# Key norms of six cached pages, computed among the first loads instead of in the decode loop

## The diff under test

For the first six pages of the first sequence, the latents and w_uk are also loaded at the start, ahead of x (w_uk, page 0 and 1) and between the first modulation weights (pages 2 to 5). There they are turned, split, multiplied and squared, and their sums are kept in `nsE`. In decode these six pages multiply only the 16 query columns; `nsE` is copied into the sums. GpSimd takes the first eight taps of the first channel block. The spreading of the softmax sums is issued by SyncE instead of ScalarE, GpSimd's second scaling of the heads comes after the first sequence's maxima, and the splits of the first gate weights move to later pages. The broadcast of the gains moves ahead of FFN 1's first product, and VectorE's clearing of three banks goes.

```diff
-TAPS_FIRST = (2, 3, 3, 0, 2, 3, 0, 3, 3, 0, 3, 3, 0, 2, 2, 2)
-GATE_PAGES = (3, 6, 9, 12)
+TAPS_FIRST = (1, 1, 1, 1, 1, 1, 3, 0, 3, 0, 3, 3, 0, 3, 0, 2)
+GATE_PAGES = (7, 9, 12, 14)
+EARLY = 6
+POOL_TAPS = 8
...
 # SyncE
+            wuk_v = x["w_uk"].rearrange("(k p) h d -> p k (h d)", p=P)
+            for c in range(2):
+                sp.dma_start(wukE[:, :, 512 * c:512 * c + 512], wuk_v[:, :, 512 * c:512 * c + 512]
+                             ).then_inc(kv2_in[6 + c], 16)
...
+            sp.wait_ge(in_wuk, 16)
+            early_pages(range(2))
             sp.dma_start(xrow[:, :, :], ...).then_inc(in_x, 16)
...
                     for half in range(2):
                         ada_load(2 * half)
+                        if half == 0:
+                            early_pages(range(2, EARLY))
                         ada_load(2 * half + 1)
...
 # GpSimd
+            early_taps()
             pool.wait_ge(o_sb, 4)
             heads_scaled(0)
-            heads_scaled(1)
             for b in range(NB):
...
+                if b == 0:
+                    heads_scaled(1)
...
 # ScalarE
+            early_hi(2)
+            early_sq(1)
+            early_hi(3)
             root(0, 3)
+            early_sq(2)
+            act.wait_ge(vec_ps, 1)
+            f(vecT[:, :], PS[:, 3, 272:272 + V_N], ACT.Copy).then_inc(vec_sb, 1)
+            for p in range(4, EARLY - 1):
+                early_hi(p)
             hi(0, 0, SLOT)
...
+            early_sq(3)
+            for p in range(4, EARLY - 1):
+                early_sq(p)
             hi(0, 1, SLOT)
             shifted(0, 0)
+            if EARLY > 4:
+                early_hi(EARLY - 1)
...
-                f(S[:, s, n, :], PS[:, b0 + bank, c:c + H], ACT.Copy)
+                i_ = f(S[:, s, n, :], PS[:, b0 + bank, c:c + H], ACT.Copy)
+                if first and n < EARLY:
+                    i_.then_inc(knsq_done, 1)
+                    return
...
 # VectorE
+                    v.tensor_copy(nsum[:, 0, 0:EARLY, :], nsE[:, :, :])
...
-                t = 0
+                t = POOL_TAPS if first else 0
...
-                    if n > 0:
+                    if first and n <= EARLY:
+                        pass
+                    elif n > 0:
                         page_sum(pg - 1, n - 1, s)
...
 # TensorE
+            def early_keys(p):
+
+                pe.wait_ge(kTEL_done, p + 3)
+                for c in range(2):
+                    if p > 0:
+                        pe.wait_ge(sqE_done, 2 * p + c - 1)
+                    for kt in range(2):
+                        a = slice(P * kt, P * kt + P)
+                        k = slice(512 * c, 512 * c + 512)
+                        i_ = product(PS[:, 6 + c, :], (kTEH[:, p % 2, a], kTEL[:, p % 2, a]),
+                                     (wukEH[:, kt, k], wukEL[:, kt, k]), kt == 0, kt == 1)
+                    i_.then_inc(knE_ps, 1)
+
+            early_turn(0)
+            early_turn(1)
+            early_keys(0)
             pe.wait_ge(in_x, 32)
...
+            early_turn(2)
+            early_keys(1)
+            early_turn(3)
+            early_keys(2)
             pe.wait_ge(csil_done, 1)
-            pe.wait_ge(ada_zero, 3)
             pe.wait_ge(x_sb, KT)
             early_squares(0, 3)
             mod_rows(0)
...
+            for p in range(4, EARLY - 1):
+                early_turn(p)
+            early_keys(3)
             mod_rows(1)
-            pe.wait_ge(root_done, 1)
+            for p in range(4, EARLY - 1):
+                early_keys(p)
             pe.wait_ge(mod_turned, 2)
...
                             if half == m == 0:
                                 mod_rows(2)
+                                if EARLY > 4:
+                                    early_turn(EARLY - 1)
                         if half == 0:
                             pe.wait_ge(in_row, 32)
+                            if EARLY > 4:
+                                early_keys(EARLY - 1)
...
-                for c0, c1, bank, at in KEYS[sq]:
+                for c0, c1, bank, at in [(0, H, 0, 0)] if first and n < EARLY else KEYS[sq]:
```

More of the change, by code:

```diff
@@ L226, in decoder_layer @@
         o = X
+        E0 = X + 24320
+        wukEH = sb("wukEH", [P, 2, D], F32R, at=E0)
+        wukEL = sb("wukEL", [P, 2, D], F32R, at=E0 + 8192)
+        kvE = sb("kvE", [P, EARLY, KL], at=E0 + 16384)
+        kTEH = sb("kTEH", [P, 2, KL], F32R, at=E0 + 22528)
+        kTEL = sb("kTEL", [P, 2, KL], F32R, at=E0 + 24576)
+        wukE = sb("wukE", [P, 2, D], at=base[0] - (base[0] - 50304))
+        sqE = sb("sqE", [P, 2, 2, 512], at=W + 16896)
+        nsE = sb("nsE", [P, EARLY, H], at=226240)
         lat = sb("lat", [P, NT, LAT], at=o)
@@ L319, in decoder_layer @@
         memz = sem("memz")
+        kTE_ps, kTEH_done, kTEL_done, knE_ps, sqE_done, nsE_done = map(
+            sem, ["kTE_ps", "kTEH_done", "kTEL_done", "knE_ps", "sqE_done", "nsE_done"])
         vec_ps, gain_ps, x_ps, st_ps = map(sem, ["vec_ps", "gain_ps", "x_ps", "st_ps"])
@@ L429, in page, with early_pages @@
                 return sp.value_load(table[0:1, ds(p, 1)], min_val=0, max_val=x["cache_kv_latent"].shape[0] - 1)
+            def early_pages(pages):
+                for p in pages:
+                    sp.dma_start(kvE[:, p, :], x["cache_kv_latent"][ds(page(p), 1), :, :].rearrange("o p n -> p (o n)")
+                                 ).then_inc(kv2_in[p], 16)
+            sp.wait_ge(in_wuk, 16)
+            early_pages(range(2))
+            sp.dma_start(xrow[:, :, :], x["x_prompt"].rearrange("o (t p) n -> p (o t) n", p=P)).then_inc(in_x, 16)
+            sp.dma_start(xsrow[:, :], x["x_sample"].rearrange("b o n -> (b o) n")).then_inc(in_x, 16)
             def page_group(i, s, g):
@@ L578, in _, with spread_sums @@
             gate_quad(0)
+            def spread_sums(part):
+                for j in range(4):
+                    for m in range(2):
+                        hd = 2 * (4 * part + j) + m
+                        sp.dma_start(rlb[VH * m:VH * m + VH, j, :],
+                                     rlT[hd:hd + 1, :].unsqueeze(1).to_broadcast([1, VH, SEQ])).then_inc(in_rl, 16)
+            sp.wait_ge(rlT_done, 1)
+            sp.wait_ge(pv_ps, PAIRS)
+            spread_sums(0)
             first_pages(1, range(4))
@@ L581, in _ @@
             sp.dma_start(wuvF[:, :, :], uv).then_inc(in_wuv, 16)
+            sp.wait_ge(o_scaled, 1)
+            spread_sums(1)
             with sp.Fori(1, 4) as i:
@@ L668, in sample_rows, with early_taps @@
                 own.wait()
+            def early_taps():
+                for t in range(POOL_TAPS):
+                    z, w = zbuf[:, 0, t:t + SEQ], wdw[:, 0, t:t + 1]
+                    if t == 0:
+                        own.done(g.tensor_scalar(ysum[:, 0:SEQ], z, w, None, ALU.mult))
+                    else:
+                        own.done(g.tensor_scalar(u[:, 1, 0:SEQ], z, w, None, ALU.mult))
+                        own.wait()
+                        own.done(g.tensor_tensor(ysum[:, 0:SEQ], ysum[:, 0:SEQ], u[:, 1, 0:SEQ], ALU.add))
+                        own.wait()
+                own.wait()
             def conv_sum(f_):
@@ L673, in conv_sum @@
                 if f_ == 0:
+                    own.done(g.tensor_tensor(u[:, 0, 0:SEQ], u[:, 0, 0:SEQ], ysum[:, 0:SEQ], ALU.add))
+                    own.wait()
                     g.tensor_copy(ysum[:, :], u[:, 0, :]).then_inc(ysum_done, 1)
@@ L751, in _, with early_hi, early_sq @@
                 act.dma_start(vrow[r:r + 1, 0:QK], x[name].rearrange("(r n) -> r n", r=1)).then_inc(in_vec, 16)
+            def early_hi(p):
+                act.wait_ge(kTE_ps, p + 1)
+                if p >= 2:
+                    act.wait_ge(knE_ps, 2 * p - 2)
+                f(kTEH[:, p % 2, :], PS[:, 5, 0:KL], ACT.Copy).then_inc(kTEH_done, 1)
+            def early_sq(p):
+                for c in range(2):
+                    act.wait_ge(knE_ps, 2 * p + c + 1)
+                    if p >= 2:
+                        act.wait_ge(nsE_done, 2 * (p - 2) + c + 1)
+                    f(sqE[:, p % 2, c, :], PS[:, 6 + c, :], ACT.Square).then_inc(sqE_done, 1)
+            for c in range(2):
+                act.wait_ge(kv2_in[6 + c], 16)
+                f(wukEH[:, :, 512 * c:512 * c + 512], wukE[:, :, 512 * c:512 * c + 512], ACT.Copy).then_inc(kTEH_done, 1)
+            early_hi(0)
+            early_hi(1)
+            act.wait_ge(c_ps, 1)
+            f(csil[:, :, :], PS[:, 3, 0:KT * NS].rearrange("p (a b) -> p a b", b=NS), ACT.Silu).then_inc(csil_done, 1)
+            for name, at in (("g_q_lat", B_GQL), ("g_kv_lat", B_GKL), ("g_q_head", B_GQH), ("g_k_head", B_GKH)):
+                z = x[name].rearrange("(r n) -> r n", r=1)
+                act.dma_start(grow[0:1, at:at + z.shape[1]], z).then_inc(in_gain, 16)
             for m in range(2):
@@ L931, in _ @@
             latent_hi()
-            act.wait_ge(in_wuk, 16)
+            act.wait_ge(in_wuk, 32)
```

(107 more changed lines are left out.)

44 lines of the change are left out of this document (17 added, 27 removed).

## The computation

```python
def _mla_keys(kv_lat, k_rope, w_uk, g_k_head):
    k_nope = jnp.einsum('btl,lhd->bthd', kv_lat, w_uk)      # 256 -> 16 heads x 64
    k_r = jnp.broadcast_to(k_rope[:, :, None, :], ...)
    return _rmsnorm(jnp.concatenate([k_nope, k_r], axis=-1), g_k_head)

def page_step(carry, pages):                                # 16 pages, 8 sequences
    return absorb(carry, cache_kv[pages], cache_kr[pages], None), None

y = lax.conv_general_dilated(buf, w_dw[:, None, :], ...) + b_dw   # 31 taps, 1024 channels
```

## The kernel as it stood

| | |
|---|---|
| time, median of 3 runs | 1143.76 us (1141.71 to 1144.06) |
| the profiled execution | 1144.05 us, span 1142.2 us |
| TensorE busy | 1121.7 us (98%) |
| VectorE busy | 778.6 us (68%) |
| ScalarE busy | 577.8 us (51%) |
| GpSimd busy | 72.0 us (6%) |
| first matmul of FFN 1 | 26.91 us after the span's start |
| product of page 0 of the first sequence | begins at 388.17 us |
| product of page 0 of the second sequence | begins at 442.08 us |

### Its profile

The page is one execution under the profiler, slowest core; times in us unless marked ns, Lnnn a source line. Parts: engine busy times, 40 slices in busy tenths (PEclk is TensorE's granted clock), DMA queues, the critical chain, the costliest instruction groups (busy, mean ns, idle before and its releaser), DMA issues.

```text
span 1142.2 us, 25289 instructions
## 1 busy us (share of the span) xinstructions
PE 1121.7 (98%) x9503; PEld 1081.4 (95%) x9503; DVE 778.6 (68%) x1323; ACT 577.8 (51%) x1149; POOL 72.0 (6%) x138
## 2 busy tenths in 40 slices
PE   5999999999999999999999999999999999999998
PEld 3999999999898898999999999999999999999998
DVE  4655553567777697888888888888757666555543
ACT  3444453346576654455545454554556545444432
POOL 2000000010000101101010110101020010000000
PEclk9899999999999999999999999999999999999999
DMA  9987578947344483021211202032247684555552
GB/s 323 315 294 268 184 253 297 347 166 220 99 140 130 104 123 74 17 68 32 52 46 36 62 21 73 14 83 70 63 146 254 230 268 131 183 183 179 175 185 70
DMA packets 166900, 170.82 MB, mean 150 GB/s; under 512 B 26036, under 2 KB 145351, under 8 KB 166805
## 3 DMA queue, kind: packets, MB, share of 16 engines
q1 hardware_dynamic: 163799, 166.83, 45.6%
q10 hardware_dynamic: 3022, 2.93, 2.5%
HBM read 167.13 MB, written 2.49 MB: 149 GB/s over the span
## 4 chain that ended last, share of the span: by engine, by line
PE 93%; DVE 2%; ACT 2%; POOL 1%; DMA 1%; ACTq 0%; issue 0%; DVEq 0%; POOLq 0%
PE PS L1919 27%; PE PS L1920 27%; PE PS L1921 27%; PE PS L1996 3%; PE PS L2406 1%; PE PS L2381 1%; PE PS L2382 1%; PE PS L2313 1%; DMA rlb<-rlT 1%; PE PS L2124 1%; PE PS L2334 1%; PE PS L2377 0%; POOL u L636 0%; DVE wL L1195 0%; PE PS L2375 0%
## 5 line engine op out<-in xcount | busy, mean ns | idle before, releaser
L1195 DVE TENSOR_TENSOR wL<-raw,wH 128x1024 fp32r<-128x1024 f32 (+2 forms) x208 | 246.0, 1189 | 213.6 <-ACT wH L739 211.3
L739 ACT ACTIVATE wH<-raw 128x1024 fp32r<-128x1024 f32 (+2 forms) x208 | 213.2, 1029 | 249.0 <-PE PS L1921 219.9
L1919 PE MATMUL PS<-uH,wH 128*128 128x264 f32 x1024 | 295.0, 288 | 4.1 <-DVE uL L1256 3.7
L1920 PE MATMUL PS<-uL,wH 128*128 128x264 f32 x1024 | 292.5, 286 | 0.0
L1921 PE MATMUL PS<-uH,wL 128*128 128x264 f32 x1024 | 292.1, 285 | 0.0
L1919 PE MATMUL PS<-wqH,kTH 128*128 128x336 f32 (+2 forms) x768 | 256.4, 334 | 0.0
L1921 PE MATMUL PS<-wqH,kTL 128*128 128x336 f32 (+2 forms) x768 | 246.8, 321 | 0.0
L1920 PE MATMUL PS<-wqL,kTH 128*128 128x336 f32 (+2 forms) x768 | 246.6, 321 | 0.0
L1919 PEld LDWEIGHTS PS<-uH,wH 128*128 128x128 f32 x1024 | 194.7, 190 | 7.7 <-issue 6.0
L1920 PEld LDWEIGHTS PS<-uL,wH 128*128 128x128 f32 x1024 | 194.9, 190 | 0.0
L1921 PEld LDWEIGHTS PS<-uH,wL 128*128 128x128 f32 x1024 | 194.4, 190 | 0.0
(11 more groups left out here) (342 smaller groups left out, 1476.7 us busy)
## 6 DMA issues: line engine op xcount, KB each, us to landing
raw<-in_w_ffn_in SPq DMA_DIRECT2D x86, 512.0 KB, 3.5
adaw<-in_w_ada SPq DMA_DIRECT2D x72, 512.0 KB, 6.4
raw<-in_w_ffn_out SPq DMA_DIRECT2D x32, 512.0 KB, 3.5
raw<-in_w_in SPq DMA_DIRECT2D x32, 512.0 KB, 4.7
kv<-in_cache_kv_latent SPq DMA_DIRECT2D x128, 128.0 KB, 2.0
raw<-in_w_ffn_out SPq DMA_DIRECT2D x16, 384.0 KB, 3.0
raw<-in_w_attn_out SPq DMA_DIRECT2D x8, 512.0 KB, 3.8
raw<-in_w_conv_out SPq DMA_DIRECT2D x8, 512.0 KB, 4.0
```

Source lines behind the costliest of these rows:

```text
L739: f(wH[:, k, 0:width], raw[:, k, 0:width], ACT.Copy).then_inc(w_hi, 1)
L1195: v.tensor_tensor(wL[:, k, 0:width], raw[:, k, 0:width], wH[:, k, 0:width].bitcast(F32), ALU.subtract).then_inc(w_lo, 1)
L1919: mm(dst, a[0], b[0], start=start, stop=False)
L1920: mm(dst, a[0], b[1], start=False, stop=False)
```

## Expected

TensorE was taken to bound the kernel at both ends of the change. From 1143.8 us, 16 us lost at the front and 14 us gained in decode gave about 1146 to 1147; predicted 1146.5 us, range 1136 to 1154.

## Timing with the edit

The edit cost 0.56% of the run time.

The kernel after took 1149.59 us (median of 4 runs, 1149.34 to 1151.05), the kernel before 1143.91 us beside it: a ratio of 1.0056, with a 95% interval of 1.0041 to 1.0071. It is slower by about 5.7 us. The span of the profiled execution grew by 5.3 us, from 1142.2 to 1147.5 us.

A forecast was written before the change was run, and what follows sets the result against it.

The forecast's parts named there:

- The start: Ahead of decode: six early key products and turnings add TensorE work, so the front ends about 16 us later.
- the stop of 3.01 us: Before the first feed-forward product: TensorE's wait stays, since ScalarE squares page 4 ahead of the modulated input's high parts.
- the serial work of TensorE: Ahead of or within the first feed-forward group: about 20.5 us added, only about 6 us of it fitting in stops.
- the better clock: At the front: a better granted TensorE clock may return a little; no size given.
- Decode: First decode sequence: shorter key products and less VectorE work gain about 14 us.
- six short pages: First decode sequence: a loop of about 1.15 us paces each page instead of 3.18, saving about 12 us.
- TensorE's short stops: First decode sequence: VectorE loses six sums and eight taps, so brief TensorE waits, about 3 us, mostly go.
- less 1 us: First decode sequence: about 1 us lost where the last heads' values are no longer hidden behind page 0.
- The sum: Whole kernel: 1143.8 + 16 - 14, about 1146 to 1147 us; 1146.5 us predicted.
- The other side: Early products fill stops nearly whole, clock stays high, front pays 8 us: about 1138 us; faster by over 0.2% had chance 0.36.

## Looking back

### Why the prediction was right in direction and size of the start, and too high on decode

The main cause of the measured loss of 5.7 us is the order of ScalarE's work at the start. With that order alone changed, and all early loads and all six early products kept, the kernel took 1143.0 us, as much as before (ratio 1.0001, 0.9991 to 1.0011), and decode began 6.7 us earlier. As the change stands, decode begins 16.4 us later and gets back 8.6 us of that in its first sequence. With the order changed it begins 9.7 us later and gets back 8.4 us there: the change as a whole then breaks even.

Two things make the start late:

- ScalarE's order, at two places. Its squares of page 4 stand ahead of the high parts of the modulated input for the first feed-forward products: this input was ready at 36.2 us, ScalarE took it at 39.20, and TensorE stopped for 2.86 us. Behind this stop TensorE's granted clock fell (0.91 on the mean from 41 to 60 us; 1.00 with the order changed). And the change moved the copy of the convolution weights from behind the high parts of the group's second half to a place ahead of them; TensorE stopped for 1.70 us. This second stop is not the price of the early products: two kernels without any, which keep the copy in its new place, stop there for 1.69 and 1.70 us.
- The early loads. With no early products at all but the loads kept ahead of x, x came to TensorE at 15.43 us instead of 7.41, and the kernel took 1143.2 us; with the loads taken away too it took 1135.2 us. In the kernel after itself x had landed by 12.8 us (the trace's semaphore updates), 5.4 us later than before, but TensorE came to it only at 15.17, behind page 0's product. Ahead of that product TensorE had waited 3.79 us for page 0's load and 1.47 us for its low part, which VectorE makes behind the split of w_uk. So there the loads and the early products delay x as one chain, and the 7.6 us between those two kernels are not the loads' price in the kernel after.

Point by point:

**The start, forecast 16 us late, measured 16.4 us.** The size was right, and so was the sentence that ScalarE's squares of page 4 keep the stop of 3.01 us before the first feed-forward product. But the account was only the serial work of TensorE, 20.5 us of which about 6 fit in stops. That leaves 14.5 us, not 16, and of the 16.4 us measured 6.7 came back with ScalarE's order alone; the sum had no price for the loads ahead of x, and the moved copy is not named in it. That 16 met 16.4 is in part luck. TensorE is indeed busy nearly without a stop from 10.5 to 37.6 us of after. Taking all that work away, with the loads kept, only moved the first feed-forward product from 40.58 to 38.78 us, because x then arrives late and TensorE keeps the lower rate longer: 64 small matmuls take 3.60 us, as in the kernel before, and 1.94 us in the kernel after. This is the better clock that the forecast said may return a little. In the order of after, 37.6 us is where the products ahead of the first feed-forward product end; what passes from there to that product at 40.58 us is ScalarE's order.

**Decode, forecast to gain 14 us, measured 8.6 us in the first sequence.** This is the term that was mis-sized. It was built as 12 us for six short pages (sixteen columns wide) at 1.15 us each instead of 3.18, the pace of a loop of turning and splitting a page; 3 us for TensorE's short stops, which were to go as VectorE loses six sums and eight taps; less 1 us. The 3 us held in size: with full products put back in decode, the side moves alone (eight taps on GpSimd, the spreading of the softmax sums issued by SyncE, the later scaling of the heads) took the first sequence from 58.1 to 54.8 us; VectorE made its six sums again in that kernel, so they were not what this took. The short pages gave 5.3 us, not 11 (the 12 less 1). They took 10.5 us together, 1.75 us each. The loop alone, at full clock, is longer than 1.15 us: the low parts of the first two pages lie 1.36 us apart, and with the short pages made 336 columns wide, at a clock of 1.00 throughout, the six took 9.1 us, 1.52 us each. The rest came with the clock, which fell to 0.50 after two short pages, and page 6 then took 5.56 us instead of 3.2. With the wide pages the first sequence took 3.1 us less. The forecast counted the clock for the start, not for decode.

**The sum.** 1143.8 + 16 - 14 gives 1145.8, and 1146.5 us was forecast; the measured 1149.6 us is 3.1 us above the forecast. By the trace the start was 0.4 us dearer than its term and the first sequence gave 5.4 us less; 2.5 us came back behind the first sequence, where nothing was forecast.

**The other side, 1138 us if the early products fill the stops, keep the clock high and the front pays only 8 us.** Its front nearly came about once ScalarE's order was changed: the stops and the fall of the clock were gone, and decode began 9.7 us late. The kernel took 1143.0 us all the same, because the first sequence gives back 8.4 us and not 14.

Still open: how much of the 7.6 us between the kernels without early products is the place of x behind the loads and how much their 1.8 MB, since x was never loaded first with the early pages kept; what each of ScalarE's two places is worth alone, since one kernel changed both; and what the low clock on the short pages costs in the whole time, since only the traces show its 3.1 and 3.5 us.

### What to carry to other kernels

Work moved into idle time brings its loads and its place in each engine's program along. Ask first what the displaced load (here x) holds up, and let no instruction that waits for the filler stand ahead of one that feeds the critical engine. When a product is cut to a few columns, the time saved is what the handover loop and the granted clock leave, so look at the clock of the next full stretch too.

### What the runs showed of the hardware that was not expected

TensorE can be busy in the records and still lose its clock: on the 16-column pages it was busy for 9.70 of 10.50 us, at a mean granted clock of 0.60, with no stop over 0.5 us; with 336 columns it was busy for 8.53 of 9.10 us, at 1.00, and faster. The Trainium skill, page "TensorE: Matmul & The Clock Gate", section "HAM oscillation — how this bites in real kernels", advises, for a kernel whose thin products lose the clock in waits for loads, to reorder the loop or to pad them. Padding kept the clock here too, with those numbers, though no load was waited for.

The granted clock of a window does not show a slow stretch at the very start. In after, the 512-column matmuls of page 0 start 0.43 us apart from 11.8 to 13.9 us and 0.23 us apart from 14.5 us on, while the window of 8.3 to 15.2 us reads a clock of 1.00:

```profile
8.30:15.20 6.90, 5.43 (x17) 4.12 (x18) 2.19 (x4) 4.53 (x8) 0.00 (x0) 1.00 1.00 368
```

The trace's record of the clock has no entry ahead of 14.1 us, and the window reads 1.00 where there is none. In the kernel before the record begins at 22.3 us, and with the early loads alone at 43.5 us; the matmuls ahead of these points run at about half the rate of those behind them.
